# The order of the latent input stage, and the place of eight small loads in their queue

## What was changed

The order of steps for groups 0 and 1 of job S changes: queries, keys, values and two gates of group 1 come before the first latent product, and the latent products of tiles 0 to 7 follow one another, with the remaining gates, the normalisations of group 2 and its transposes between some of them. On GpSimd's queue, the loads of `identb`, `maskb`, `selb` and the constant rows stand behind all four modulation blocks, no longer behind the first. Job P's order is as before.

```diff
--- before.py
+++ after.py
@@ -485,27 +485,25 @@
                 for ti in tiles:
                     yield "mo", ti
                     yield "turn", (1, ti)
+                yield "query", 1
+                for ti in range(4, 8):
+                    yield "kv", ti
+                for ti in (4, 5):
+                    yield "mo", ti
                 yield "lat", 0
-                yield "query", 1
+                yield "mo", 6
                 yield from late(1)
-                yield "kv", 4
+                yield "norm", 8
+                yield "mo", 7
                 yield from late(2)
-                yield "kv", 5
+                yield "norm", 9
                 yield from late(3)
-                for ti in (4, 5):
-                    yield "norm", 2 * ti
-                    yield "kv", ti + 2
-                    yield "norm", 2 * ti + 1
-                    if ti == 4:
-                        yield "latent", 3
-                        yield "mo", 4
-                        yield "lat", 4
-                    else:
-                        yield "mo", 5
-                        yield from late(5)
+                yield "norm", 10
+                yield from late(4)
+                yield "norm", 11
+                yield from late(5)
                 for ti in (6, 7):
                     yield "turn", (2, 2 * ti - 12)
-                    yield "mo", ti
                     yield "turn", (2, 2 * ti - 11)
                     yield from late(ti)
                 continue
@@ -1772,13 +1770,12 @@
         S, P = jobs
         for b in range(4):
             pool.dma_start(out=S.wab[b][:], in_=wa_v[:, :, b * 512:(b + 1) * 512]).then_inc(*l_wab[b](b))
-            if b == 0:
-                pool.dma_start(out=identb[:], in_=c_ident).then_inc(*l_identb(0))
-                pool.dma_start(out=maskb[:], in_=c_mask.rearrange("d s t -> s d t")).then_inc(*l_identb(1))
-                pool.dma_start(out=selb[:], in_=c_sel).then_inc(*l_identb(2))
-                for k in range(2):
-                    pool.dma_start(out=mu[k][0:12, :], in_=c_rows[0:12, 0:512]).then_inc(*l_identb(3 + 2 * k))
-                    pool.dma_start(out=gu[k][12:15, :], in_=c_rows[12:15, 512:640]).then_inc(*l_identb(4 + 2 * k))
+        pool.dma_start(out=identb[:], in_=c_ident).then_inc(*l_identb(0))
+        pool.dma_start(out=maskb[:], in_=c_mask.rearrange("d s t -> s d t")).then_inc(*l_identb(1))
+        pool.dma_start(out=selb[:], in_=c_sel).then_inc(*l_identb(2))
+        for k in range(2):
+            pool.dma_start(out=mu[k][0:12, :], in_=c_rows[0:12, 0:512]).then_inc(*l_identb(3 + 2 * k))
+            pool.dma_start(out=gu[k][12:15, :], in_=c_rows[12:15, 512:640]).then_inc(*l_identb(4 + 2 * k))
         load_in(S)
         step = gpsimd_in(q, S)
         for ji, J in enumerate(jobs):
```

## What the kernel has to compute

```python
mod = (jax.nn.silu(cond) @ w_ada + b_ada)[..., None, :]
sh1, sc1, g1, sh2, sc2, g2 = jnp.split(mod, 6, axis=-1)
h = _rmsnorm(x, norm1_g) * (1 + sc1) + sh1
mq, mk, mv, mo, gates, q_lat, kv_lat, k_rope = _split_cols(h @ w_in, IN_SIZES)
...
hm = _rmsnorm(hm, mlstm_norm_g.reshape(M_HEADS, M_HEAD_DIM)).astype(x.dtype)
hm = (hm * jax.nn.sigmoid(mo.reshape(B, T, M_HEADS, M_HEAD_DIM))).reshape(B, T, M_WIDTH)
ckv = _rmsnorm(kv_lat, kv_lora_g)
q = _mla_queries(q_lat, q_lora_g, w_q_up, q_head_g, rope)
k, v = _mla_keys_values(ckv, k_rope, w_kv_up, k_head_g, rope)
```

## Where the time went without the edit

| what | us |
|---|---|
| median of 3 runs | 1370.38 |
| lowest, highest | 1368.68, 1395.23 |
| the profiled execution's own time | 1370.98 |
| its span on the slowest core (core 4) | 1369.2 |
| spans of the eight cores | 1360.3 to 1369.2 |
| TensorE busy, of the span | 1090.7 (80%) |
| VectorE, ScalarE busy | 599.6, 597.7 (44% each) |
| GpSimd busy | 407.2 (30%) |

### One profiled run, no edit

The page is one execution under the profiler, slowest core; times in us unless marked ns, Lnnn a source line. Parts: engine busy times, 40 slices in busy tenths (PEclk is TensorE's granted clock), DMA queues, the critical chain, the costliest instruction groups (busy, mean ns, idle before and its releaser), DMA issues.

```text
span 1369.2 us, 18863 instructions; the slowest of 8 cores (1360.3 to 1369.2 us)
## 1 busy us (share of the span) xinstructions
PE 1090.7 (80%) x5899; PEld 518.4 (38%) x6001; DVE 599.6 (44%) x1088; ACT 597.7 (44%) x1232; POOL 407.2 (30%) x343
## 2 busy tenths in 40 slices
PE   0178787667988886899999897985686479999997
PEld 0134443333333332444444343442443234444443
DVE  0103332765564554643333332237688654333333
ACT  1035654557999996222111315456664322122111
POOL 4001114212122343443243431121144433433343
PEclk9999998878999999999999999988656589999999
DMA  9990111961000301991653993013005389272502
GB/s 152 179 159 30 63 32 23 147 99 30 2 2 1 63 1 31 231 139 17 107 74 82 173 192 72 10 28 68 2 8 33 25 194 172 34 123 38 87 32 92
DMA packets 72611, 104.35 MB, mean 76 GB/s; under 512 B 14668, under 2 KB 45188, under 8 KB 72516
## 3 DMA queue, kind: packets, MB, share of 16 engines
q0 software_dynamic: 43904, 64.04, 31.8%
q1 hardware_dynamic: 28612, 39.12, 11.0%
HBM read 153.80 MB, written 11.89 MB: 121 GB/s over the span
## 4 chain that ended last, share of the span: by engine, by line
PE 60%; DVE 12%; ACT 9%; issue 8%; DMA 6%; POOL 2%; SPq 1%; another core or an unknown queue 1%; DVEq 1%; ACTq 0%; POOLq 0%
PE pbig_p L1085 16%; PE psm_p L1074 15%; PE pst_s L948 5%; PE pbig_p L778 3%; PE ppo_s L956 3%; DMA xt_S<-xs 3%; PE pbig_p L797 3%; PE psm_p L767 2%; ACT Eb_S L1269 2%; PE pbig_p L1053 2%; PE pbig_p L787 2%; DMA xmid_P<-xp 1%; DVE kw_P L1639 1%; DMA xt_P<-xp 1%; SPq L2004 1%
## 5 line engine op out<-in xcount | busy, mean ns | idle before, releaser
L1269 ACT ACTIVATE Eb_S<-pst_s,ssk_S 128x512 bf16<-128x512 f32 x288 | 172.0, 707 | 12.3 <-PE pst_s L948 12.0
L948 PE MATMUL pst_s<-QT_S,KT_S 96*128 96x512 bf16 x288 | 110.3, 384 | 20.2 <-ACT Eb_S L1269 17.1
L1085 PE MATMUL pbig_p<-wd_S,ub_S 128*128 128x512 bf16 x501 | 114.7, 385 | 5.5 <-DVE ub_S L1745 4.9
L1947 POOL TENSOR_TENSOR xmid_S<-xmid_S,tmp_S 128x1024 f32<-128x1024 f32 x32 | 75.1, 2346 | 135.9 <-DVE tmp_S L1753 135.9
L1330 ACT ACTIVATE rl_P<-psm_p 128x512 bf16<-128x512 f32 x64 | 38.2, 597 | 175.1 <-PE psm_p L1074 173.7
L1947 POOL TENSOR_TENSOR xmid_P<-xmid_P,tmp_P 128x1024 f32<-128x1024 f32 x32 | 75.1, 2346 | 131.6 <-DVE tmp_P L1753 131.6
L1330 ACT ACTIVATE rl_S<-psm_p 128x512 bf16<-128x512 f32 x64 | 38.1, 597 | 172.3 <-PE psm_p L1074 154.4
L1085 PE MATMUL pbig_p<-wd_P,ub_P 128*128 128x512 bf16 x501 | 111.6, 379 | 0.6
L1074 PE MATMUL psm_p<-h2T_S,wu_S 128*128 128x512 bf16 x502 | 111.3, 379 | 0.5
L1074 PE MATMUL psm_p<-h2T_P,wu_P 128*128 128x512 bf16 x502 | 111.3, 379 | 0.5
L956 PE MATMUL ppo_s<-Eb_S,V_S 128*128 128x512 bf16 x268 | 101.6, 381 | 8.4 <-DVE poc_S L1611 8.3
(11 more groups left out here) (413 smaller groups left out, 1925.7 us busy)
## 6 DMA issues: line engine op xcount, KB each, us to landing
xt_S<-xs SPq DMA_DIRECT2D x16, 512.0 KB, 6.5
wabb_S<-w_ada POOLq DMA_DIRECT2D x8, 1024.0 KB, 9.0
wu_S<-w_up POOLq DMA_DIRECT2D x4, 2048.0 KB, 17.9
wd_S<-w_dn POOLq DMA_DIRECT2D x4, 2048.0 KB, 29.0
wu_P<-w_up POOLq DMA_DIRECT2D x4, 2048.0 KB, 18.2
wd_P<-w_dn POOLq DMA_DIRECT2D x4, 2048.0 KB, 28.6
waba_S<-w_ada POOLq DMA_DIRECT2D x4, 1024.0 KB, 33.5
wi_S<-w_in POOLq DMA_DIRECT2D x4, 1024.0 KB, 68.7
```

Source lines behind the costliest of these rows:

```text
L948: mm = pe.matmul(ps[:, col:col + w], lhsT=J.KT[0:96, h, kt * 128:(kt + 1) * 128], rhs=J.QT[0:96, h, q0:q0 + w], start=True, stop=True)
L1085: mm = pe.matmul(pb[:, nb * 512:(nb + 1) * 512], lhsT=ub[:, fb, cols], rhs=wd[:, fb, nb * 512:(nb + 1) * 512], start=fb == 0, stop=fb == 7)
L1269: e = act.activation(out=J.Eb[n % J.NE][:, col:col + w], in_=where[(j, "st", n)][:, col:col + w], func=AF.Exp, scale=J.ssk[:, kt, h:h + 1])
L1947: pool.tensor_tensor(out=J.xmid[:, ti, :], in0=J.xmid[:, ti, :], in1=J.tmp[ti % 2][:], op=ALU.add).then_inc(*up_pool(j, "xmid", qq, ti))
```

## Forecast, written ahead of the run

The prediction took TensorE, fed one step at a time by a chain over four engines, to bound the reordered stretch. Adding 20.6 us of lost hiding and about 5 us for the clock, it predicted 1396 us, 80% range 1383 to 1411.

## On the chip

Run time went up by 2.0%.

The changed kernel takes 1398.26 us (median; lowest 1397.39) against 1370.79 us (lowest 1368.68): ratio 1.0203, 95% interval 1.018 to 1.0227, 27.5 us slower. A few executions of most kernels fell in a slower state of the chip; every ratio here, and every median and mean from here on, is of the others, and a ratio, which is estimated with its interval, can differ from the quotient of two medians by up to 0.0015. The changed kernel's profiled execution took 1397.39 us, the span of its slowest core (core 5) is 1395.4 us.

What follows compares the result with a forecast made beforehand.

Steps and rivals of the forecast that it cites:

- A chain of 4.94 us behind each latent product: Between a latent product's end and its tile's transposes, VectorE, ScalarE, VectorE and GpSimd work on the result for 4.94 us.
- 20.6 us for the work that no longer hides in the gaps: Behind the latent products: 3.1 us lost at tile 0, 9.0 at tiles 1 to 3, 4.9 and 3.6 later; together 20.6.
- About 5 us for the clock: In the reordered stretch: five latent products at 1.5 us more under a reduced clock, less a little slack, add about 5 us.
- the 40% assumed: In the reordered stretch TensorE was expected to work about 40% of some 50 us.
- Nothing for the moved loads: At the start: the moved small loads are a few hundred small packets, the transfers' total stays the same; nothing counted.
- All of it on the path: Behind the reordered stretch, later groups and the stage's barrier follow in order, so the whole 20.6 us lies on the path.
- The rival: At the start: earlier weights remove 15 us of waits, and the clock holds: 1375 us; no separate chance given.

## Looking back

### Why the prediction was right, but for the price of the clock

The main cause of the 27.5 us is the order: it empties the gaps between the latent products of tiles 0 to 7. The new order alone, with the loads left in place, took 1.0206 of the time before; the moved loads alone took 1.0003. In the stretch from the second group's transposes to tile 7's latent product the change costs 29.3 us (64.5 to 93.8, mean of eight cores), about 20 as idle time and 9 as a lower clock; the rest of the kernel keeps it.

- **A chain of 4.94 us behind each latent product, over VectorE, ScalarE, VectorE and GpSimd.** Right, and unchanged by the change: from a product's end at 155.09 to its last transposes at 160.03 us it was 4.94 again.
- **20.6 us for the work that no longer hides in the gaps.** Right: with useless matmuls in the gaps, which keep the clock up and leave the chain as it is, the stretch was 19.5 and 20.1 us longer than before. On core 4 TensorE's idle time in it grew by 18 us, from 10.7 to 28.8.
- **About 5 us for the clock.** The direction was right, the size about half: useless matmuls in the same gaps take 9.2 to 9.5 us off the stretch and, where the order alone was changed, 9.4 us off the mean span of the eight cores. The term took five products at 1.5 us more, from the one slowed product of the kernel before (3.76 us). That is 7.5 us, and 2.5 of it were taken off as slack that nothing measured shows. On core 4 six products ran at 4.2 to 4.8 us instead of 2.3 to 2.5, some 1.9 us more each, and the transposes between them were slow too. The sixth came from a gap that was only half filled: behind tiles 0 and 1 a gate of 1.8 us stood in the gap of 4.94, and on every core the product behind one of these two gaps took 3.7 to 4.2 us.

  A product has 8 x (512 + 176) = 5,504 columns: 2.29 us at 2.4 GHz, 4.59 at 1.2, so the six ran wholly or mostly at the lower level, with a mean granted clock of 0.80 and 0.67 in two stretches of 30 us. TensorE was also busier than the 40% assumed, 28.3 of the 52 us from 155 to 207, since the slowed products themselves take longer.

  By the Trainium skill's page "TensorE: Matmul & The Clock Gate", Part 1: The HAM clock gate, a quiet TensorE is throttled to 1.2 GHz and activity releases it; the trace agrees, with 2.2 to 4.4 us of idle time in the gap before each slow product, and a clock of 1.00 and 0.94 in the two stretches once the gaps were filled. The same 2.2 us also stood once before a product that ran at 2.28 us.
- **Nothing for the moved loads.** Right: ratio 1.0003 (0.9984 to 1.0022). They are seven loads. The identity matrix for the transposes landed 37.9 us after its issue instead of 13.5, at 43.1 us, and the first transposes still began at 57.93 against 58.16 us, right behind the last modulation product, as before. Though issued behind all four modulation blocks, it landed after the third (38.9 us) and before the fourth (51.4 us). The Trainium skill's page "DMA: Bandwidth & Descriptors", Two DMAs through the same engine are not ordered, says that within one queue of one engine descriptors start in order, and that nothing orders transfers across the 16 engines; the landing times fit both: the load landed later than before, and yet ahead of a block issued before it.
- **All of it on the path.** Right: in each of the seven kernels measured against the one before the stretch and the whole kernel differ from before by amounts within 2 us of each other.
- **The rival: 15 us of waits for weights and for the second group's tiles vanish, and the clock holds.** It did not happen: after the change the three waits are 4.1, 5.0 and 4.8 us, where they were 6.6, 4.1 and 4.6.

That 1396 us came within 3 us of 1398.26 is in part luck: the mis-sized term was the smaller one. 20.6 + 5 were predicted; 20 + 9 were measured in the stretch and 27.5 in the slowest core's time. The 2 us between the last two are no more than the slowest core scatters: with the order alone changed, the mean span of the eight cores grew by 29.0 us, and so did the stretch.

### What to carry to other kernels

Where one engine is fed through a long chain over other engines, count what stands between a product and the step that needs its result; moving independent work out of there costs what it hid, its duration up to the length of the chain, minus what is put in its place. If the work must move, issue the next product ahead of the transposes of the last, so that two chains are in flight: here this took 20.8 of 29.3 us back, with the moved work left in its new place. And price empty gaps on TensorE twice, once as idle time and again for the matmuls behind them: 20 and 9 us here.

### What the runs showed of the hardware

Useless matmuls made the kernel shorter: 14 of 512 columns in each of five gaps (3.2 us), 8 in two more, raised the granted clock of core 4 in two stretches of 30 us from 0.79 and 0.67 to 1.00 and 0.94; the stretch from the second group's transposes to tile 7's product fell from 93.5 to 84.0 us, and the mean span of the eight cores from 1395.1 to 1385.7 us.

The clock came back while a product was running: behind 4.35 us of idle time and the transposes, the last slow product started at 202.58 us with a granted clock of 0.50, which held to 206 us, was 0.96 in the next microsecond, and 1.00 in the keys and values behind it (3.40 us for 15 matmuls).
